# Column sums in place of row sums for the conditioning vectors of a diffusion layer

**Profile.** The page is one execution under the profiler, slowest core; times in us unless marked ns, Lnnn a source line. Parts: engine busy times, 40 slices in busy tenths (PEclk is TensorE's granted clock), DMA queues, the critical chain, the costliest instruction groups (busy, mean ns, idle before and its releaser), DMA issues.

```text
span 3812.2 us, 58861 instructions
## 1 busy us (share of the span) xinstructions
PE 3530.2 (93%) x20872; PEld 3104.9 (81%) x20872; DVE 2882.2 (76%) x3746; ACT 1185.9 (31%) x1898; POOL 1172.7 (31%) x986
## 2 busy tenths in 40 slices
PE   7999999999996978985699999999999999999897
PEld 3688888888884863445699999999999999999895
DVE  2565665566464332999699999999999999999997
ACT  1222322332233212115633333333333333333331
POOL 1444444444432524011022222222222222222231
PEclk9999999999997998998899999999999999999998
DMA  9443333333335423213699999999999999999995
GB/s 384 143 132 122 121 125 117 124 121 124 127 100 183 150 72 110 77 55 125 225 352 369 375 370 369 374 366 375 376 366 374 374 367 376 370 368 373 348 369 224
DMA packets 229498, 950.09 MB, mean 249 GB/s; under 512 B 21882, under 2 KB 63418, under 8 KB 154050
## 3 DMA queue, kind: packets, MB, share of 16 engines
q1 hardware_dynamic: 171826, 542.48, 39.1%
q0 software_dynamic: 55296, 402.68, 27.0%
q10 hardware_dynamic: 2320, 4.23, 0.3%
HBM read 914.57 MB, written 33.62 MB: 249 GB/s over the span
## 4 chain that ended last, share of the span: by engine, by line
DVE 18%; DVEq 17%; issue 6%; ACT 4%; PE 4%; DMA 1%; ACTq 0%; SPq 0%; POOLq 0%
DVEq L1986 16%; DVE Ub L1984 7%; ACT UH L1199 3%; DVE acc_r L1992 3%; DVE UL L1203 3%; DVE VL L1948 2%; DVE acc_x L1992 1%; DVE GB L1954 1%; PE PS L1833 1%; PE PS L1834 1%; PE PS L1835 1%; ACT AHa L1895 1%; DVEq L1971 1%; DMA VR<-peer_vt 1%; DMA Vb<-peer_v,stage 0%
## 5 line engine op out<-in xcount | busy, mean ns | idle before, releaser
L1217 PE MATMUL PS<-xh,UH 128*128 128x320 f32 x2048 | 633.5, 309 | 17.7 <-POOL UL L1203 17.7
L1834 PE MATMUL PS<-AL,VH 128*128 128x320 f32 x2048 | 643.0, 314 | 0.0
L1218 PE MATMUL PS<-xl,UH 128*128 128x320 f32 x2048 | 633.7, 309 | 0.0
L1219 PE MATMUL PS<-xh,UL 128*128 128x320 f32 x2048 | 633.6, 309 | 0.0
L361 PE MATMUL PS<-hH,WH 128*128 128x512 f32 (+1 forms) x1312 | 479.8, 366 | 1.5 <-ACT mvT L625 1.0
L1786 POOL DMA_INDIRECT Vb<-peer_v,stage x192 | 242.2, 1261 | 768.0 <-DVE acc_r L1992 511.9
L362 PE MATMUL PS<-hL,WH 128*128 128x512 f32 (+1 forms) x1312 | 461.4, 352 | 0.0
L363 PE MATMUL PS<-hH,WL 128*128 128x512 f32 (+1 forms) x1312 | 461.1, 351 | 0.0
L1833 PE MATMUL PS<-AHa,VH 128*128 128x320 f32 x1024 | 327.4, 320 | 97.1 <-DVE AL L1958 69.5
L1786 POOL DMA_INDIRECT Ub<-peer_u,stage x192 | 224.2, 1168 | 578.6 <-DVE Ub L1984 531.0
L1217 PEld LDWEIGHTS PS<-xh,UH 128*128 128x128 f32 x2048 | 385.3, 188 | 17.8 <-issue 17.8
(11 more groups left out here) (331 smaller groups left out, 7248.0 us busy)
## 6 DMA issues: line engine op xcount, KB each, us to landing
UR<-peer_ut SPq DMA_DIRECT2D x128, 1024.0 KB
VR<-peer_vt SPq DMA_DIRECT2D x256, 512.0 KB
AW<-wada SPq DMA_DIRECT2D x128, 512.0 KB, 3.5
WR<-wseq SPq DMA_DIRECT2D x224, 256.0 KB, 2.7
wr<-wmod SPq DMA_DIRECT2D x32, 1024.0 KB, 10.4
gates_dram<-GS SPq DMA_DIRECT2D x10, 2048.0 KB, 9.0
GB<-gates_dram SPq DMA_DIRECT2D x32, 640.0 KB
oR<-wout SPq DMA_DIRECT2D x32, 512.0 KB, 3.3
```

Source lines behind the costliest of these rows:

```text
L1217: pe.matmul(dst, UH[:, j % 2, k, :], xh[:, k, :], start=(k == 0), stop=False)
L1218: pe.matmul(dst, UH[:, j % 2, k, :], xl[:, k, :], start=False, stop=False)
L1219: last = pe.matmul(dst, UL[:, j % 2, k, :], xh[:, k, :], start=False, stop=(k == KT - 1))
L1834: pe.matmul(low, VH[:, slot, j, cols], AL[:, :, b, :], start=False, stop=False)
```

**Old kernel.**

| quantity | value |
|---|---|
| median of three runs | 3813.9 us (3813.42 to 3816.69) |
| the profiled execution, its own time | 3813.9 us |
| span of the profile | 3812.2 us |
| TensorE (PE) busy | 3530.2 us, 93% |
| VectorE (DVE) busy | 2882.2 us, 76% |
| ScalarE (ACT) busy | 1185.9 us, 31% |
| GpSimd (POOL) busy | 1172.7 us, 31% |
| busy tenths of PE in slices 1 to 14 of 40 | 79999999999969 |
| busy tenths of DVE in slices 1 to 14 of 40 | 25656655664643 |

**Computes.**

```python
sh1, sc1, g1, sh2, sc2, g2 = jnp.split((jax.nn.silu(c) @ lp['w_ada'] + lp['b_ada'])[:, None, :], 6, axis=-1)
y, yc = token_mixer(modulate(x, sh1, sc1), modulate(xc, csh1, csc1), lp, row, col, lam_init, need_ctx_out)
x = layer_norm(DEEPNORM_ALPHA * x + g1 * y, lp['ln1_g'], lp['ln1_b'])
x = layer_norm(DEEPNORM_ALPHA * x + g2 * peer_ffn(modulate(x, sh2, sc2), lp), lp['ln2_g'], lp['ln2_b'])
```

**Modification.** The sum over the partitions uses the piece of `acc` as the stationary operand, 128 of its columns at a time, with a single column of ones moving. Eight such products a head put the sums into eight columns of PSUM, and VectorE copies them, four at a time, into `colR`, which holds all four vectors as columns. The first four products (the first half of `acc`) stand ahead of the attention product `pv` of query block 0, and the other four ahead of `pv` of block 3, where they wait for the last piece of the head's weights. After the last head VectorE adds the bias, TensorE turns `colR` into 64 rows, ScalarE keeps them, and SyncE stores the rows, and the columns of g2, to memory. The load, bias sum, store and turning of the rows in the next stage are gone, and the columns of g2 are loaded near the kernel's end.

```diff
@@ stage of the heads, SyncE @@
+                    sp.wait_ge(dve_conv, 2 * H)
+                    sp.dma_start(bcR[:], bcolr).then_inc(s_tab, 16)
...
+                    sp.wait_ge(s_arow, 1)
+                    sp.dma_start(vec_dram.rearrange("a (q c) -> (a q) c", c=P), rowR[:]).then_inc(s_arow, 16)
+                    sp.dma_start(col_dram, colR[:, 3 * KT:4 * KT]).then_inc(s_arow, 16)
+                    sp.wait_ge(s_arow, 1 + 32)
@@ TensorE @@
                     def m2(h):
                         pe.wait_ge(dve_m1, h + 1)
-                        pe.wait_ge(s_akeep, h + 1)
...
-                    def ada_rows(h):
-
-                        pe.wait_ge(s_aused, PIECES * h + PIECES + 2 * ADA_SLOTS)
-                        for a in range(2):
-                            last = pe.matmul(PS[0:1, 4 + a, :], ones1[:], acc[:, a, :], start=True, stop=True)
-                        last.then_inc(s_arow, 1)
+                    def ada_columns(h, a):
+
+                        pe.wait_ge(s_aused, PIECES * h + KT * a + KT + 2 * ADA_SLOTS)
+                        for q in range(CHUNK // P):
+                            pe.matmul(PS[:, 7, 384 + q:385 + q], acc[:, a, q * P:(q + 1) * P], ones1[:], start=True, stop=True)
 
                     def pv(h, q):
                         pe.wait_ge(act_wt, 4 * h + q + 1)
+                        if q in (0, LT - 1):
+                            ada_columns(h, q // (LT - 1))
                         for t in range(LT + CT):
...
                         if proj:
                             qtr(g, "dq", 3); m1(g); qtr(g, "dk", 0)
-                        ada_rows(h)
+                        else:
+                            pe.wait_ge(s_acols, 1)
+                            pe.transpose(PS[0:4 * REST, 0, 0:P], colR[:], ident).then_inc(s_apT, 1)
                         outT(h)
@@ ScalarE @@
-                    def keep_rows(h):
-                        act.wait_ge(s_arow, h + 2)
-                        act.activation(rowA, PS[0:1, 4:6, :].rearrange("p a c -> p (a c)"), ACT.Copy).then_inc(s_akeep, 1)
-                        act.wait_ge(s_akeep, h + 2)
-                        act.dma_start(vec_dram.rearrange("a (q c) -> (a q) c", c=2 * CHUNK)[bass.ds(h, 1), :], rowA).then_inc(s_astore, 16)
...
-                        keep_rows(h)
+                        if not proj:
+                            act.wait_ge(s_apT, 1)
+                            act.activation(rowR[:], PS[0:4 * REST, 0, 0:P], ACT.Copy).then_inc(s_arow, 1)
                         store(h, 1, at_stored)
@@ VectorE @@
                     def keep_att(h, q):
                         dve.wait_ge(pe_p, 4 * h + q + 1)
+                        if q in (0, LT - 1):
+                            dve.tensor_copy(colR[:, bass.ds(8 * h + 4 * (q // (LT - 1)), 4)], PS[:, 7, 384:388])
                         dve.tensor_copy(on[:, q, :], PS[:, 7, 256:384]).then_inc(dve_pn, 1)
...
                         keep_att(h, 3)
+                        if not proj:
+                            dve.wait_ge(s_tab, 48 + 1 + 16)
+                            dve.drain()
+                            dve.tensor_tensor(colR[:], colR[:], bcR[:], ALU.add).then_inc(s_acols, 1)
                         att_norm(h)
@@ next stage, SyncE @@
-                    rows = vec_dram.rearrange("a (q c) -> (a q) c", c=P)
-                    sp.dma_start(rowR[:], rows).then_inc(s_ld3, 16)
-                    sp.dma_start(rowB[:], bcolr).then_inc(s_ld3, 16)
+                    vector(0)
                     sp.dma_start(x1[:], x.rearrange("(t p) d -> p t d", p=P)).then_inc(s_x3, 16)
-                    sp.wait_ge(s_akeep, H + 2)
-                    sp.dma_start(rows, rowR[:]).then_inc(s_ld3, 16)
...
@@ last stage, SyncE @@
                         if i:
+                            sp.dma_start(g2c[:], col_dram).then_inc(s_back[0], 16)
                             sp.dma_start(g2row[:], vec_dram[3:4, :].partition_broadcast(P)).then_inc(s_back[0], 16)
```

More of the change, by code:

```diff
@@ L114, in program @@
         vec_dram = nc.dram_tensor("vec_dram", (4, D), f32, kind="Internal").ap()
+        col_dram = nc.dram_tensor("col_dram", (P, KT), f32, kind="Internal").ap()
         phase_a = ExitStack()
@@ L167, in program @@
         s_aused = sem("ada_pieces_added")
-        s_arow, s_akeep, s_astore = sem("ada_rows_summed_and_turned"), sem("ada_rows_kept_and_biased"), sem("ada_rows_stored")
+        s_acols, s_apT, s_arow = sem("ada_columns_ready"), sem("ada_columns_turned"), sem("ada_rows_kept_and_stored")
         s_mix = [sem("mixer_output_loaded0"), sem("mixer_output_loaded1")]
@@ L238, in program @@
             dmflat = DM[:].rearrange("p a b t -> p (a b t)")
-            rowA = dmflat[0:1, 4 * SEQ - 2 * CHUNK:4 * SEQ]
             E = dmflat[:, 0:2 * T].rearrange("p (a t) -> p a t", a=2)
@@ L247, in program @@
             on = hn
+            colR = sb("colR", [P, 4 * REST], ctx=phase_a)
             ones1 = sb("ones1", [P, 1], ctx=phase_a)
+            bcR = over("bcR", "cw", [P, 4 * REST])
+            rowR = over("rowR", "WH", [4 * REST, P])
             mixT = over("mixT0", "hH", [P, KT, SEQ], skip=8 * KT * CHUNK)
@@ L701, in keep_wt @@
                         act.activation(WT[:].rearrange("p t c -> p (t c)"), PS[:, 6:8, :].rearrange("p b c -> p (b c)")[:, 0:T], ACT.Copy).then_inc(act_wt, 1)
-                    def keep_rows(h):
-                        act.wait_ge(s_arow, h + 2)
-                        act.activation(rowA, PS[0:1, 4:6, :].rearrange("p a c -> p (a c)"), ACT.Copy).then_inc(s_akeep, 1)
-                        act.wait_ge(s_akeep, h + 2)
-                        act.dma_start(vec_dram.rearrange("a (q c) -> (a q) c", c=2 * CHUNK)[bass.ds(h, 1), :], rowA).then_inc(s_astore, 16)
                     def stage_a(h):
[L710 to L713, removed]
+                        keep_dq(h); state_decay(h); decay(h, 0); decay(h, 1); decay(h, 2); decay(h, 3)
+                        keep_dk(h); keep_dv(h); rms(0, dve_ss, h + 1, act_rs)
                     def stage_b(h, proj):
@@ L769, in _ @@
                     act.wait_ge(at_stored, 16 * H + 1)
-                    act.wait_ge(s_astore, 16 * H + 1)
                 @block.gpsimd
@@ L955, in ada @@
                             if k == 0:
-                                if a == 0:
-                                    dve.wait_ge(s_arow, h + 1)
                                 dve.tensor_scalar(acc[:, a, :], AW[:, i % (2 * ADA_SLOTS), :], silc[:, 0, k:k + 1], None, ALU.mult).then_inc(s_aused, 1)
@@ L998, in _ @@
                             dve.tensor_copy(sel[:, g, 32 * d:32 * d + H], picks[0:32 * GRP, src:src + H])
-                    for s in (ml_stored, at_stored, s_arow, s_akeep, s_astore):
+                    for s in (ml_stored, at_stored):
                         dve.drain().then_inc(s, 1)
@@ L1116, in program @@
         nmr = sb("nmr", [P, LT])
-        rowR = sb("rowR", [4 * REST, P])
-        rowB = sb("rowB", [4 * REST, P])
         h2 = mixT[:].rearrange("p k t -> p (k t)").rearrange("p (t d) -> p t d", t=LT)
@@ L1138, in program @@
         gate = over("gate", "mixT", [P, NS, ROWS], skip=(KT + 1) * COL)
-        assert (KT + 1) * COL + 4 * NS * ROWS + 4 * KT <= DT * ROW
-        g2c = over("g2c", "mixT", [P, KT], skip=(KT + 1) * COL + 4 * NS * ROWS)
+        assert (KT + 1) * COL + 4 * NS * ROWS <= DT * ROW
         stage = over("stage", "lng", [P, 2, ROWS], u32, skip=tail + 4 * NS * ROWS)
@@ L1288, in _ @@
                         out_unit(sp, 0, u)
-                    sp.wait_ge(s_ld3, 16 * 3)
-                    for i in range(3):
+                    for i in range(1, 3):
                         vector(i)
@@ L1371, in _ @@
                             last.then_inc(s_hTpe, 1)
-                    pe.wait_ge(s_akeep, H + 2)
-                    pe.transpose(PS[:, 5, 0:4 * REST], rowR[:], ident[0:4 * REST, 0:4 * REST]).then_inc(s_arow, 1)
                     pe.wait_ge(s_hTev, 16)
@@ L1508, in _ @@
                     act.activation(xh[:], h2T[:, :, 0:DTOK], ACT.Copy).then_inc(s_xh, 1)
-                    act.wait_ge(s_arow, H + 2)
-                    act.activation(g2c[:], PS[:, 5, 3 * KT:4 * KT], ACT.Copy)
                     keep_scores(0)
@@ L1560, in _ @@
                         dve.drain().then_inc(s_gpe, 1)
-                    dve.wait_ge(s_ld3, 16 * 2)
-                    dve.tensor_tensor(rowR[:], rowR[:], rowB[:], ALU.add).then_inc(s_akeep, 1)
-                    dve.wait_ge(s_ld3, 16 * 6)
+                    dve.wait_ge(s_ld3, 48)
                     dve.wait_ge(s_x3, 16 * 4)
@@ L1721, in program @@
             eyeA = over("eyeA", "vecs", [P, P], skip=xl_at + 2 * ROW + 4 * P)
+            g2c = over("g2c", "vecs", [P, KT], skip=xl_at + 2 * ROW + 8 * P)
             ending = lambda s: isinstance(s, int) and s in LAST
@@ L1854, in x_part @@
                     def x_part(t):
-                        pe.wait_ge(s_back[min(t, 1)], 16 * (3 if t else 2))
```

(7 more changed lines are left out.)

**After the run.** Change in run time: +0.87%.

The changed kernel takes 3847.55 us, the median of four runs (3845.15 to 3850.86), against 3813.95 us: 33.6 us slower, a ratio of 1.0087 with a 95% interval of 1.0069 to 1.0105. The direction was forecast; the size was not, and 3847.55 us lies above the range of 3817 to 3834 us.

The account below looks back on a forecast made before the run. TensorE was taken to set the time in the loop over the heads. 8 to 13 us in seven heads, plus 5 us in the last, less 2 us for the bias round trip, gave 3827 us, between 3817 and 3834 us.

Parts of the forecast that it names:

- a wait that TensorE would newly have: Ahead of `pv` of block 3: TensorE stands still 1.9 us for VectorE's last piece; net 1.1 to 1.9 us more a head.
- 5 us in the last head: Last head: its `pv` 2.9 us later, about 3 us for products, copies and bias sum; put at 5 us.
- a round trip of the bias: Next stage: it loses the bias round trip, for which the forecast took 2 us back.
- its main step: Loop over the heads: TensorE sets the time, so what it gains or loses in a head counts seven times.
- The price of a one-column product: TensorE in each head: 0.06 to 0.11 us a record, 16 records, 1.0 to 1.8 us a head.
- The forecast's own terms for the last head: Last head: `pv` 2.9 us later, and about 3 us for products at the slower pitch, copies and bias sum.
- The forecast's strongest other case: Loop: products far below 0.06 us, VectorE not late, 1.3 us a head back, 3806 us; chances faster 0.07, same 0.14.

**Why the prediction was wrong in size.**

The forecast was 13 us slower, by 1.1 to 1.9 us a head for a wait that TensorE would newly have, and 5 us in the last head, less 2 us for a round trip of the bias that falls away; measured were 33.6 us. The direction held, and so did its main step: TensorE is the bound of the loop, and it now waits in every head for VectorE's last piece of the weights. The main cause of the measured outcome is that new place of four products, a wait of about 1.2 us and the half clock that follows it: 18.9 us of the 24.3 us by which six periods of the loop grew. Moved behind a projection quarter, where VectorE has ended, the same products brought no wait and no half clock, and the kernel took 3832.3 us in place of 3847.55 us. With a copy on ScalarE that the change also moved put back as well, it took 3823.25 us.

Six periods of the loop, added up from the changed kernel's trace:

| cause | us in six periods | in the forecast |
|---|---|---|
| wait for the last piece, 0.99 to 1.76 us a head | 7.0 | 1.9 us a head, 11.4 |
| half clock behind it, 1.7 us a head, twice that in one | 11.9 | none |
| wait for the projected keys, 0.94 us a head | 5.6 | none |
| eight one-column products, 1.72 us, for the row sum, 1.81 us | -0.5 | 0 to -4.8 |
| sum | 24.0 | 6.6 to 11.4 |
| measured | 24.3 | |

**The half clock was the step that was missing.** The prediction priced the standstill at its own length. The trace of the changed kernel shows the granted clock fall to half, 1.2 GHz, in each of the seven heads of the loop right behind the wait and the four products, for 3.4 us (in one head from among the products on, for 6.8 us); before, it held at full, 2.4 GHz, from head 0 to head 6. Two runs take the pair apart. With the products kept and the wait removed the clock stayed at full in seven heads of seven. With the wait alone put into the kernel before, 0.99 to 1.76 us long, it stayed at full in seven of seven as well, and that kernel took 11.5 us more than before, not the 25 to 30 us that half clock in each head would have made of it. So in these runs it came with both together: a standstill, and products of a single moving column behind it, which hold TensorE for 0.9 us with one column each. The pair does not settle it alone: in a kernel that had the same wait and products, but the keys copied early, the clock fell in only four heads of seven, and why stays open. Whether a longer standstill without the products would do the same was not run either. The Trainium skill, in "TensorE: Matmul & The Clock Gate" (Part 1: The HAM clock gate), says that how busy TensorE has recently been decides between the two rates. This trace agrees. In these runs a wait of up to 1.76 us with products of 128 columns behind it did not lower the clock, while one of 0.99 us with one-column products behind it did.

**A move of ScalarE's work was overlooked.** The change also puts the copy of the projected keys behind all four of ScalarE's decay tiles. The prediction does not speak of it. TensorE's context half of the value projection then waits 0.94 us a head for the PSUM bank that the copy reads. With that copy put back the wait is gone, and the kernel took 3834.6 us.

**The wait was read off one of the longest heads.** It was forecast at 1.9 us, from the last piece at 1099.06 us and the product's start at 1097.20 us, in head 6 of the kernel before. The other heads of that trace differ: in heads 0, 1, 4 and 5 the last piece ends only 1.10 to 1.19 us behind the start of that `pv`, in heads 2, 3 and 6 1.86 us, and the mean is 1.46 us. In head 1, before, VectorE ends at 433.54 us:

```profile
428.57 4.97 DVE L960 SCALAR_TENSOR_TENSOR acc<-AW,silc,acc 128x512 f32<-128x512 f32 x6
...
432.37 1.50 PE L472 MATMUL PS<-V,WT 128*128 128x128 f32 x12
```

With the wait alone put into the kernel before, it was 1.48 us on average. In the changed kernel six heads of seven are of the short kind (0.99 to 1.30 us) and one of the long (1.76 us), 1.18 us on average. Why more heads are short there stays open.

**The price of a one-column product was right, near the upper end.** Forecast 0.06 to 0.11 us a record; measured 0.81 / 8 = 0.10 us in the first group of head 6 and 0.91 / 8 = 0.11 us in the second, against 0.125 us with 128 columns moving. The exchange itself gives back 0.09 us a head.

**The last head cost 7.4 us, not 5, and the stages behind it gave nothing back in all.** The forecast's own terms for the last head, 2.9 and about 3 us, add up to 5.9 and not to 5. The last head's `pv` waits 3.92 us in place of 0.90 us, 3.0 us more, and the two groups of products take 1.73 and 1.69 us at the slower clock there. Those are 6.4 us. Another 0.84 us is the wait for the keys; together 7.2 us. In the kernel with the products behind the quarter and the keys' copy put back, 5.4 us of it remain.

Of the 2 us that the dropped bias round trip was to return, about 1 us came. It did not come at the first output product, which started 10.13 us after the last head's end before and 10.59 us after it now: in both kernels TensorE waits there for GpSimd's low parts of the weights (9.5 us), not for the round trip. But the last product of the queries in the next stage starts 463.5 us after that first output product, against 464.7 us before and 464.3 us in the kernel before with the wait alone. It is lost again further on: behind that product the changed kernel takes 2129.1 us to its end, against 2125.9 and 2127.0 us in those two, so the whole part is 2.0 us longer. Product by product, the changed kernel is 1.9 us ahead of the kernel before at 2350 us behind the first output product and 2.1 us late at 2507 us, while the small load that the change adds is issued only at 2527 us; so that load does not cause it. The kernel with the wait alone, which has the old end, lost 2.0 us in the same stretch. What moves this part stays open.

The forecast's strongest other case holds a small slip as well: 1.3 us a head in seven heads are 9.1 us, so its time would be about 3805 us, not 3806.

**What to carry to other kernels.**

Before an engine that sets the time is made to do a small job earlier, look up in the trace when the job's last input is ready, in every turn of the loop and not in one, and put the job behind the next large piece of work that does not need it. Here a standstill of about 1.2 us with four one-column products behind it cost TensorE another 1.7 us at half clock, so check the granted clock behind a standstill as well as the wait. Read every reordered line of a diff: a copy moved by two places in another engine's queue cost 0.94 us in each head here.

**What the runs showed of the hardware that was not expected.**

The granted clock of TensorE fell to half behind a standstill of 0.99 us followed by four one-column f32 products (0.91 us), and held behind standstills of up to 1.76 us followed by ordinary products of 128 columns. It did not fall each time: in one kernel it held in three heads of seven behind 1.08 to 1.23 us and the same products. A product with one moving column and 128 stationary columns in f32 took two records of 0.10 to 0.11 us each, hardly less than the 0.125 us of a record with 128 moving columns.
